# Sums of the second projection's weights computed beside the first projection and kept in DRAM; its products accumulate in two PSUM banks with ScalarE reading in between

## The chip, the cores and the metric

One core of one Trainium2 chip runs the whole program. The metric is device time in microseconds (us) of one execution. Engines: TensorE (PE; its weight loads are shown apart as PEld), VectorE (DVE), ScalarE (ACT), GpSimd (POOL), and SyncE (SP), which here only issues DMAs. Each engine runs its own instruction stream in order and meets the others at semaphores: a wait holds everything that stands behind it in that stream.

## The reference, cut to what matters

Two layers over 2048 prompt rows and 32 sample rows (2080 columns in all), model width 1024. Each layer projects the normed rows with one combined weight, mixes, gates and projects back:

```python
for l in range(DEPTH):
    h_p = rmsnorm(y_p, norm_pre[l]); h_s = rmsnorm(y_s, norm_pre[l])
    mk_p, mv_p = mem_kv(mem_prompt, mem_norm[l], w_mem_kv[l])
    if l % 2 == 0:   # forgetting attention, paged cache for the sample rows
        q, k, v, lf, xq_p, g_p = split_fox(h_p @ fox_w_in, fox_b_f)
        mix_p = fox_prompt(q, k, v, lf)
    else:            # multi-scale pooling
        u_p, xq_p, g_p = split_pool(h_p @ pool_w_in)     # 1024 x 3072
        mix_p = multiscale_pool(u_ext_p, arange(t), pool_w_group, pool_scale)
    y_p = y_p + rmsnorm(gated_out(mix_p, mem_attend(xq_p, mk_p, mv_p), g_p, w_out[l]), norm_post[l])
```

The change concerns `h @ pool_w_in` of layer 1, and what is prepared for it during `h @ fox_w_in` of layer 0.

## The kernel before

**The stages.** `project_pass` is the first projection: 82 column tiles of 128 (41 tiles of `fox_w_in` for the first half of the rows, then the same 41 for the second). In the first half a tile is three chunks of 352 columns of rows, each of 24 matmuls (8 k-tiles, three terms: high*high, high*low, low*high). Attention and the first output projection follow, then `strassen_pass` (line 455), the second projection, then the last output projection.

**The second projection.** It works on 12 pairs of column tiles for each of 3 groups of rows, 36 jobs in all, each by Strassen's scheme in Winograd's form: 7 products instead of 8. A product is 12 matmuls (4 k-tiles, three terms) over 336 or 352 columns. Of the 7 weight operands three are quarters of the weight (A11, A12, A22) and four are sums of quarters (S1 to S4). POOL makes the four sums of each job (`weight_sum`, line 592) from the quarters that `load(q)` brings (1 MB, line 556). ACT rounds each operand to its high part (`high`, L738) and DVE subtracts to get the low part (`low`, L645), three products ahead. The products go into three PSUM banks. `evict` on ACT reads A11 into `part` (L758) and A12 into the output (L763); `combine` on DVE (L679) does five additions per job.

**Order of the work around it.** A `Work` is a side job with a step list for each engine and a plan of due times. `Beside.advance(at)` (line 123) emits, inside each engine's stream, every step that is due at position `at`; the unit of `at` is one tile in `project_pass`, one job in `strassen_pass`. Each engine calls it at the same positions, so a side step stands at a fixed place between the main instructions. In `project_pass` a position is a quarter of a chunk: tile 4, chunk 0, last quarter is 4.33.

**What the steps of the prediction touch.** On SP, `load(t + 2)` of the weights stands in chunk 0 of tile t, `store(t - 1)` in chunk 1 of tile t. The staging buffer of the outputs, `z_st`, holds two tiles: ACT's eviction of tile t waits for the store of tile t - 2 (line 418). PE has two banks for the chunks and waits for the eviction of the one before the last (line 362). The side job `kv` (`memory_rows`, plan (1.6, 0), (9, 15), (17, 30)) loads eight weight tiles for each layer through SP (L1349), splits them on DVE (L1412, L1414) and multiplies on PE (L1437 to L1439), one weight tile every half tile of the pass. On POOL, `project_pass` begins with line 311, `beside.advance(EARLY)`, and then a loop of 128 iterations that each read a page number and issue one 4 KB DMA (L313 to L320). Only after the wait at line 320 does it call `beside.advance(0)` and walk through the positions.

Of the kernel before, what the change touches and what calls it, by code (L numbers as in the profile page):

```python
# [15 lines left out]
P = 128  # L16
# [140 lines left out]
def project_pass(nc, tag, const, banks, w, halves, columns, zT, bufs, rows, works, past_gates=None, left=None):  # L157
# [33 lines left out]
    with ExitStack() as s:  # L191
# [117 lines left out]
        def _(pool):  # L309
            beside = Beside(works, "pool", pool)  # L310
            beside.advance(EARLY)
            if past_gates:
                pool.dma_start(ptab[:, :], page_table.rearrange("(o b) n -> o (b n)", o=1)).then_inc(pt_in, 16)  # L313
                pool.wait_ge(pt_in, 16)
# [5 lines left out]
                pool.wait_ge(past_in, 16 * DB * PAGES)  # L320
# [125 lines left out]
def strassen_buffers(nc, stack, tag):  # L446

    shapes = [("t_hi", [P, 7, KT // 2, Group.WIDEST], F32R), ("t_lo", [P, 7, KT // 2, Group.WIDEST], F32R),
              ("w_raw", [P, 2, KT, 2 * P], F32), ("w_sum", [P, 4, KT // 2, P], F32),
              ("w_hi", [P, 4, KT // 2, P], F32R), ("w_lo", [P, 4, KT // 2, P], F32R),  # L450
              ("z_st", [P, 2, 2, 2 * Group.WIDEST], F32), ("part", [P, 3, Group.WIDEST], F32)]
    return [stack.enter_context(nc.sbuf_tensor(f"{n}_{tag}", shape, dt)) for n, shape, dt in shapes]


def strassen_pass(nc, tag, banks, w, groups, columns, zT, bufs, raw, tmp, later, rows, works):
# [13 lines left out]
    t_hi, t_lo, w_raw, w_sum, w_hi, w_lo, z_st, part = bufs  # L469
    NP, NG, KH, R, Q = len(columns) // 2, len(groups), KT // 2, 4, 2  # L470
    N = NG * NP * 7
    A11, S2, S3, A12, S1, A22, S4 = range(7)
    FIRST_USE = {S1: 0, S2: 1, S3: 2, S4: 3}
    BUILT = [[0, 1, 2, 3, 4, 5, 6] if g == 0 else [0, 2, 3, 1, 4, 5, 6] for g in range(NG)]
    BUILD_AT = [1, 3, 4, 5, 5, 6, 7]
    with ExitStack() as s:
        c = Core(nc, s, tag)
        w_in = [c.sem(f"w_loaded{u}") for u in range(2)]
        sum_d, whi_d, wlo_d = c.sem("w_sums"), c.sem("w_hi_done"), c.sem("w_lo_done")
# [4 lines left out]
        w_v = w.rearrange("(k p) n -> p k n", p=P)  # L484
# [19 lines left out]
        def quarter(q, tile, kh):  # L504
            return w_raw[:, q % 2, KH * kh:KH * (kh + 1), tile * P:(tile + 1) * P]

        def stationary(m):

            q, i = divmod(m, 7)
            if i in FIRST_USE:  # L510
                n = (S1, S2, S3, S4).index(i)
                return w_sum[:, n, :, :]
            return quarter(q, *{A11: (0, 0), A12: (0, 1), A22: (1, 1)}[i])
# [10 lines left out]
        def accumulator(m):  # L524

            q, i = divmod(m, 7)
            role = "ABCADCD"[i]
            return banks[{"A": 0, "B": 1 + q % 2, "C": 2 - q % 2, "D": 1 + q % 2}[role]]

        def slots():  # L530
            for n in range(N):
                for half in range(Q):
                    yield n, *divmod(n, 7), half, (n + (half + 1) / Q) / 7

        def builds(n):

            q, i = divmod(n, 7)
            out = []
            if q == 0:
                out += [(0, x) for x in range(7) if x == i + 1]  # L540
            for qq, at in ((q, i), (q - 1, i + 7)):
                if qq >= 0 and (qq + 1) % NP == 0 and (qq + 1) // NP < NG:
                    out += [((qq + 1) // NP, x) for x in range(7) if BUILD_AT[x] == at]
# [4 lines left out]
        def _(sp):  # L548
            beside = Beside(works, "sp", sp)

            def load(q):
                if q >= 2:
                    sp.wait_ge(wlo_d, 7 * (q - 2) + A22 + 1)
                    sp.wait_ge(sum_d, 4 * (q - 1))
                col = columns[2 * (q % NP)][0]
                sp.dma_start(w_raw[:, q % 2, :, :], w_v[:, :, col:col + 2 * P]).then_inc(w_in[q % 2], 16)

            def store(q, tile):
                row, g = columns[2 * (q % NP) + tile][1], q // NP
                if gated(q):  # L560
                    sp.wait_ge(silu_d, gated_before(q) + 2 - tile)
                else:
                    sp.wait_ge(dve_d, 5 * q + 5 - tile)
# [2759 lines left out]
```

## Time and profile before

| | us |
|---|---|
| three runs | 3430.72, 3435.37, 3435.74 |
| median | 3435.37 |
| the profiled execution | 3434.42 |
| its span | 3432.6 |
| first projection with its side work | about 0 to 1300 |
| attention and first output projection | about 1300 to 2311 |
| second projection with its side work | about 2311 to 3100 |
| rest and last output projection | about 3100 to 3432.6 |

PE is busy for 3208.1 us, 93% of the span; DVE for 46%, ACT 36%, POOL 22%. The span is cut in 40 slices of 86 us; a digit is the busy share of a slice in tenths, and PEclk is the clock that TensorE was granted, in tenths of full speed.

### The profile page before, as it was taken

How to read it: one execution, taken by the hardware profiler on the slowest of the kernel's cores; microseconds unless marked ns; L12 is line 12 of the kernel's file. 1: busy time of each engine (PE TensorE's matmuls, PEld its weight loads, DVE VectorE, ACT ScalarE, POOL GpSimd, SP SyncE). 2: the span in 40 equal slices, each digit the busy share in tenths (PEclk: the TensorE clock that was granted, in tenths of full speed). 3: DMA queues.
4: the chain of work that ended last, by engine and by line, in shares of the span. 5: the costliest groups of instructions: out<-in, count | busy, mean ns of one | idle time of the engine just before them, and what ended most of it. 6: DMA issues, size and time to landing. Idle time of an engine off the chain costs nothing. (4 is left out here: it accounts for less than half of the span.)

```text
span 3432.6 us, 53641 instructions
## 1 busy us (share of the span) xinstructions
PE 3208.1 (93%) x19865; PEld 2781.0 (81%) x19865; DVE 1576.7 (46%) x2934; ACT 1247.2 (36%) x2411; POOL 764.1 (22%) x922
## 2 busy tenths in 40 slices
PE   7999999999999999999999999987988988776999
PEld 7999999777777777788888888876978887674887
DVE  4232223232333226555555543327766786775332
ACT  4112232223222225455656641215553544322211
POOL 3310000001111112333334310004442453441000
PEclk9999999999999999999999999998999999997999
DMA  5435443679999854422322234414744433556431
GB/s 158 139 115 163 145 119 108 191 251 301 309 313 317 262 175 127 158 87 81 95 84 84 92 123 141 131 58 161 264 145 138 157 131 133 177 183 198 143 108 55
DMA packets 417761, 542.04 MB, mean 158 GB/s; under 512 B 53383, under 2 KB 300744, under 8 KB 416079
## 3 DMA queue, kind: packets, MB, share of 16 engines
q1 hardware_dynamic: 394663, 470.90, 43.4%
q0 software_dynamic: 22848, 67.78, 6.0%
q8 instruction: 160, 2.62, 0.3%
q14 instruction: 90, 0.74, 0.1%
HBM read 408.96 MB, written 129.99 MB: 157 GB/s over the span
## 5 line engine op out<-in xcount | busy, mean ns | idle before, releaser
L719 PE MATMUL bank<-t_hi_p,w_hi_p 128*128 128x352 f32 (+1 forms) x1008 | 338.0, 335 | 66.5 <-DVE t_lo_p L650 22.8
L719 PE MATMUL bank<-t_lo_p,w_hi_p 128*128 128x352 f32 (+1 forms) x1008 | 332.2, 330 | 0.0
L719 PE MATMUL bank<-t_hi_p,w_lo_p 128*128 128x352 f32 (+1 forms) x1008 | 331.9, 329 | 0.0
L2306 PE MATMUL bank<-w_hi_o,b_hi_o 128*128 128x512 f32 x782 | 305.7, 391 | 16.5 <-DVE w_lo_o L2232 16.5
L395 PE MATMUL bank<-h00hi,w_hi_p 128*128 128x352 f32 x960 | 317.4, 331 | 4.0 <-DVE h00lo L1522 3.1
L395 PE MATMUL bank<-h00hi,w_lo_p 128*128 128x352 f32 x960 | 309.3, 322 | 0.0
L395 PE MATMUL bank<-h00lo,w_hi_p 128*128 128x352 f32 x960 | 309.1, 322 | 0.0
L2307 PE MATMUL bank<-w_hi_o,b_lo_o 128*128 128x512 f32 x782 | 305.3, 390 | 0.0
L2308 PE MATMUL bank<-w_lo_o,b_hi_o 128*128 128x512 f32 x782 | 305.2, 390 | 0.0
L1192 PE MATMUL bank<-pT_fa,v_fa 128*128 128x256 f32 x1092 | 272.1, 370 | 4.4 <-issue 2.4
L395 PE MATMUL bank<-h01hi,w_hi_p 128*128 128x512 f32 x640 | 267.2, 417 | 0.0
L719 PEld LDWEIGHTS bank<-t_hi_p,w_hi_p 128*128 128x128 f32 x1008 | 198.7, 197 | 78.2 <-issue 76.7
L395 PE MATMUL bank<-h01hi,w_lo_p 128*128 128x512 f32 x640 | 251.6, 393 | 0.0
L395 PE MATMUL bank<-h01lo,w_hi_p 128*128 128x512 f32 x640 | 250.6, 392 | 0.0
L2752 DVE COPY kT_sf<-bank 128x512 f32<-128x512 f32 x128 | 88.6, 692 | 348.0 <-PE bank L2680 348.0
L422 ACT ACTIVATE z_st_p<-bank 128x352 f32<-128x352 f32 (+2 forms) x202 | 104.5, 518 | 369.2 <-PE bank L395 367.3
L601 POOL TENSOR_TENSOR w_sum_p<-w_raw_p 128x512 f32<-128x512 f32 x72 | 110.4, 1534 | 571.3 <-DMA w_raw_p<-in_pool_w_in 309.5
L1231 ACT COPY pT_fa<-bank 128x512 f32<-128x512 f32 (+2 forms) x320 | 162.7, 519 | 183.7 <-PE bank L1207 182.2
L1192 PEld LDWEIGHTS bank<-pT_fa,v_fa 128*128 128x128 f32 x1092 | 191.2, 191 | 26.3 <-issue 4.0
L719 PEld LDWEIGHTS bank<-t_lo_p,w_hi_p 128*128 128x128 f32 x1008 | 198.0, 196 | 1.2
L719 PEld LDWEIGHTS bank<-t_hi_p,w_lo_p 128*128 128x128 f32 x1008 | 197.8, 196 | 0.0
L2721 ACT COPY kT_sf<-bank 128x512 f32<-128x512 f32 x128 | 74.9, 585 | 319.0 <-PE bank L2680 319.0
(396 smaller groups left out, 7102.3 us busy)
## 6 DMA issues: line engine op xcount, KB each, us to landing
k_raw_sf<-in_cache_fox_k SPq DMA_DIRECT2D x128, 512.0 KB, 5.3
v_raw_sf<-in_cache_fox_v POOLq DMA_DIRECT2D x128, 512.0 KB, 5.9
w_raw_p<-in_fox_w_in SPq DMA_DIRECT2D x80, 512.0 KB, 4.9
w_raw_p<-in_pool_w_in SPq DMA_DIRECT2D x36, 1024.0 KB, 5.3
z<-z_st_p SPq DMA_DIRECT2D x64, 512.0 KB
b_raw_o<-bT SPq DMA_DIRECT2D x32, 768.0 KB, 6.3
z<-z_st_p SPq DMA_DIRECT2D x48, 352.0 KB, 2.6
out<-tok_p SPq DMA_DIRECT2D x64, 256.0 KB, 4.1
```

The source lines that it names most:

```text
L395: last = nc.tensor.matmul(bank[:, 0:width], wt[:, u, k, :], h[:, k, at0:at0 + width], start=(m == 0), stop=(m == MM - 1))
L422: nc.scalar.activation(z_st[0:rows_t, t % 2, at0:at0 + width], bank[0:rows_t, 0:width], tiles[t][2]).then_inc(z_read, 1)
L601: nc.gpsimd.tensor_tensor(w_sum[:, n, :, :], a, b, op).then_inc(sum_d, 1)
L719: last = nc.tensor.matmul(bank[:, 0:wd], st, mv, start=(m == 0 and i in (A11, S2, S3, S1)), stop=(m == 3 * KH - 1), skip_group_check=True)
L1192: last = nc.tensor.matmul(OUT[J % 2][0][:, c0:QW], vn, pT[:, J % 2, n, c0:QW], start=(n == 0), stop=(n == QB * (j + 1) - 1))
L1231: nc.scalar.copy(pT[:, J % 2, 4 * p:4 * p + nk, a * P:(a + 1) * P], T_BANKS[g % 2][:, 0:nk * P].rearrange("p (n q) -> p n q", q=P)).then_i ...
L2306: nc.tensor.matmul(bank(t, half)[:, :], bh, w_hi, start=(k == 0), stop=False)
L2307: nc.tensor.matmul(bank(t, half)[:, :], bl, w_hi, start=False, stop=False)
L2308: last = nc.tensor.matmul(bank(t, half)[:, :], bh, w_lo, start=False, stop=(k == NK - 1))
L2721: nc.scalar.copy(kT[:, s // 2 % 2, 0:4, s % 2 * P:(s % 2 + 1) * P], T_BANKS[0][:, :].rearrange("p (h n) -> p h n", h=4)).then_inc(ka_d, 1)
L2752: nc.vector.tensor_copy(kT[:, s // 2 % 2, 4:8, s % 2 * P:(s % 2 + 1) * P], T_BANKS[1][:, :].rearrange("p (h n) -> p h n", h=4)).then_inc(k ...
```

## The change

During the first half of the first projection a new side job, `weight_sums`, computes the sums of `pool_w_in`. Its plan is (2, 0), (40, 50). It goes through 24 units (12 pairs of column tiles, two k-tiles of each half at a time). For each, SP issues four loads of 128 KB, POOL makes four sums of 128x256, and SP waits for them and stores all seven operands (0.9 MB) to the DRAM tensor `ws`; the wait and the store are a step of their own, the one after the loads. In the second projection `load` brings the seven operands of a job from `ws` (1.8 MB) in place of the quarters, and POOL's `weight_sum` is gone. A11, S2, S3 and A22 accumulate in one bank, which ACT reads after A11, S2, S3 and A22; the copy after A11 goes into the other bank, where A12 is accumulated on it. S1 and S4 accumulate in a third bank, and DVE adds it twice a job to what ACT read. S4 of a job moves behind A11 of the next one. The load of a job is issued one product group later, and the plan of the pooling side job shifts by 0.4. The page table's load uses the loop's semaphore, since one is needed elsewhere.

```diff
-            pt_in, past_in = c.sem("page_table_loaded"), c.sem("past_gates_loaded")
+            past_in = c.sem("past_gates_loaded")
...
-                pool.dma_start(ptab[:, :], page_table.rearrange("(o b) n -> o (b n)", o=1)).then_inc(pt_in, 16)
-                pool.wait_ge(pt_in, 16)
+                pool.dma_start(ptab[:, :], page_table.rearrange("(o b) n -> o (b n)", o=1)).then_inc(past_in, 16)
+                pool.wait_ge(past_in, 16)
...
-                pool.wait_ge(past_in, 16 * DB * PAGES)
+                pool.wait_ge(past_in, 16 + 16 * DB * PAGES)
...
+A11, S2, S3, A12, S1, A22, S4 = range(7)
+def weight_sums(nc, stack, tag, base, w, pairs, ws, plan):
+    KH, KC = KT // 2, 2
+    NC = KH // KC
+    c = Core(nc, stack, tag)
+    st = nc.alloc_sbuf_tensor_at(f"st_{tag}", [P, 7, KC, P], F32, offset=base)
+    a21 = nc.alloc_sbuf_tensor_at(f"a21_{tag}", [P, KC, P], F32, offset=base + 4 * 7 * KC * P)
+    q_in, sum_d, out_d = c.sem("quarters_loaded"), c.sem("sums_ready"), c.sem("sums_stored")
+    units = [(q, n) for q in range(len(pairs)) for n in range(NC)]
+    NU = len(units)
+    STEPS = 2 * NU + 2
+    w_v = w.rearrange("(k p) n -> p k n", p=P)
+    def sp(sp):
+        for i in range(STEPS):
+            u = (i - 1) // 2
+            if i % 2 and u < NU:
+                q, n = units[u]
+                if u:
+                    sp.wait_ge(out_d, 16 * u)
+                for kind, tile, kh in ((A11, 0, 0), (A12, 0, 1), (A22, 1, 1), (None, 1, 0)):
+                    dst = a21[:, :, :] if kind is None else st[:, kind, :, :]
+                    k, col = KH * kh + KC * n, pairs[q] + tile * P
+                    sp.dma_start(dst, w_v[:, k:k + KC, col:col + P]).then_inc(q_in, 16)
+            if i % 2 == 0 and i:
+                u = i // 2 - 1
+                q, n = units[u]
+                sp.wait_ge(sum_d, 4 * (u + 1))
+                sp.dma_start(ws[q, :, :, KC * n:KC * (n + 1), :], st[:, :, :, :]).then_inc(out_d, 16)
+            if i == STEPS - 1:
+                sp.wait_ge(out_d, 16 * NU)
+            yield
+    def pool(pool):
+        for i in range(STEPS):
+            u = (i - 1) // 2
+            if i % 2 and u < NU:
+                pool.wait_ge(q_in, 64 * (u + 1))
+                for n, (to, a, b, op) in enumerate(((S1, a21[:, :, :], st[:, A22, :, :], ALU.add),
+                                                    (S3, st[:, A11, :, :], a21[:, :, :], ALU.subtract),
+                                                    (S2, st[:, S1, :, :], st[:, A11, :, :], ALU.subtract),
+                                                    (S4, st[:, A12, :, :], st[:, S2, :, :], ALU.subtract))):
+                    if n >= 2:
+                        pool.wait_ge(sum_d, 4 * u + (1 if n == 2 else 3))
+                    nc.gpsimd.tensor_tensor(st[:, to, :, :], a, b, op).then_inc(sum_d, 1)
+            yield
+    return Work(STEPS, plan, dict(sp=sp, pool=pool))
...
+    NJ = NG * NP
+    N = NJ * 7
+    jobs = []
+    for q in range(NJ):
+        jobs += [(q, A11)] + ([(q - 1, S4)] if q else []) + [(q, S2), (q, A12), (q, S3), (q, S1), (q, A22)]
+    jobs.append((NJ - 1, S4))
+    place = {job: n for n, job in enumerate(jobs)}
+    BUILT, FREED = [A11, S2, A12, S3, S1, A22, S4], [1, 3, 4, 5, 6, 7, 9]
...
+            if i in (S1, S4):
+                return banks[2][:, 0:width(q)]
+            return banks[(q + (i == A12)) % 2][:, 0:width(q)]
...
-                    sp.wait_ge(wlo_d, 7 * (q - 2) + A22 + 1)
-                    sp.wait_ge(sum_d, 4 * (q - 1))
-                col = columns[2 * (q % NP)][0]
-                sp.dma_start(w_raw[:, q % 2, :, :], w_v[:, :, col:col + 2 * P]).then_inc(w_in[q % 2], 16)
+                    sp.wait_ge(wlo_d, place[q - 2, S4] + 1)
+                sp.dma_start(w_raw[:, q % 2, :, :, :], ws[q % NP]).then_inc(w_in[q % 2], 16)
...
-            for n in range(4):
-                weight_sum(0, n)
+            token_sum(0, A22)
...
+                if i not in (S1, S4):
...
+                dve.wait_ge(act_d, 5 * q + (4 if i == S1 else 2))
...
+                nc.vector.tensor_tensor(z_st[:, u, tile, wd:2 * wd], part[:, u, tile, 0:wd], accumulator(q, i), ALU.add).then_inc(dve_d, 1)
...
-                        pe.wait_ge(act_d, 2 * q)
-                    elif i == A12:
-                        pe.wait_ge(act_d, 2 * q + 1)
-                    elif i in (S2, S3) and q:
-                        pe.wait_ge(dve_d, 5 * (q - 1) + (4 if i == S2 else 5))
-                    elif i in (S1, A22, S4):
-                        pe.wait_ge(dve_d, 5 * q + {S1: 1, A22: 2, S4: 3}[i])
+                        pe.wait_ge(act_d, 5 * (q - 1) + 3)
+                    if i == S2:
+                        pe.wait_ge(act_d, 5 * q + 1)
+                    if i == A12:
+                        pe.wait_ge(act_d, 5 * q + 1)
+                    if i == S3:
+                        pe.wait_ge(act_d, 5 * q + 2)
+                    if i == A22:
+                        pe.wait_ge(act_d, 5 * q + 4)
+                    if i == S1 and q:
+                        pe.wait_ge(dve_d, 2 * q)
+                    if i == S4:
+                        pe.wait_ge(dve_d, 2 * q + 1)
...
+                    last = nc.tensor.matmul(bank, st, mv, start=(m == 0 and i in (A11, S1)),
...
+                        nc.tensor.matmul(banks[q % 2][:, wd:wd + more], st, mv[:, 0:more], start=False, stop=False, skip_group_check=True)
...
+                act.wait_ge(z_done, m + 1)
                 if i == A11:
-                    act.wait_ge(z_done, m + 1)
                     if q:
-                        act.wait_ge(dve_d, 5 * (q - 1) + 1)
-                    nc.scalar.copy(part[:, 0, 0:wd], bank[:, 0:wd]).then_inc(act_d, 1)
-                if i == A12:
-                    act.wait_ge(z_done, m + 1)
+                        act.wait_ge(act_d, 5 * q)
+                    nc.scalar.copy(accumulator(q, A12), accumulator(q, i)).then_inc(act_d, 1)
+                if i in (S2, S3):
                     if q >= 2:
-                        act.wait_ge(z_out[q % 2], stored(q - 2))
-                    nc.scalar.activation(z_st[:, q % 2, 0, 0:wd], bank[:, 0:wd], func(q)).then_inc(act_d, 1)
+                        act.wait_ge(dve_d, 2 * (q - 2) + 2)
+                    nc.scalar.copy(part[:, u, 0 if i == S2 else 1, 0:wd], accumulator(q, i)).then_inc(act_d, 1)
+                if i in (A12, A22):
+                    if q >= 2 and i == A12:
+                        act.wait_ge(z_out[u], stored(q - 2))
+                    nc.scalar.activation(z_st[:, u, 0 if i == A12 else 1, 0:wd], accumulator(q, i), func(q)).then_inc(act_d, 1)
...
+    POOL_TILES = [(D + i * P, D + i * P, ACT.Copy) for i in range(XH)] + [(D + XW + D + i * P, D + XW + D + i * P, ACT.Silu) for i in range(XH)]
+    POOL_TILES += [(i * P, i * P, ACT.Copy) for i in range(KT)] + [(D + XW + i * P, D + XW + i * P, ACT.Silu) for i in range(KT)]
+    ws = scratch("ws", (len(POOL_TILES) // 2, P, 7, KT // 2, P))
...
+                sums = weight_sums(nc, sems, "ws", chunk0.base + 4 * 2 * D, pool_w_in, [t[0] for t in POOL_TILES[::2]], ws, [(2, 0), (40, 50)])
...
+                             [making, norm, kv, sample, gates, fox, prompt, late, head, sums], (page_table, cache_logf, past, ptab), left)
...
-                                 [(31.6, 0), (33.4, 12), (34.4, 14), (35.4, 16), (35.99, 17)],
+                                 [(31.6, 0), (33.8, 12), (34.8, 14), (35.8, 16), (35.99, 17)],
```

## Rows read from the trace of the kernel before

**Rows 1.** The page: PE's busy tenths in 40 slices.
```profile
PE   7999999999999999999999999987988988776999
```

**Rows 2.** Windows of two stages: length, busy us (count) by engine, PEclk, DMA share, GB/s.
```profile
0.00:1300.00 1300.00, 1269.16 (x9299) 1084.31 (x9300) 394.15 (x679) 350.03 (x673) 162.91 (x300) 1.00 0.64 203
...
2311.00:3100.00 789.00, 660.83 (x4052) 622.67 (x4052) 576.65 (x806) 354.99 (x679) 331.70 (x238) 0.93 0.51 164
```

**Rows 3.** Timeline of POOL, 0 to 300 us: start, duration, engine, line, operation, [idle before].
```profile
11.55 0.54 POOL L318 DMA_DIRECT2D past<-in_cache_fox_logf  x1 [1.00 <-issue]
...
214.91 0.53 POOL L318 DMA_DIRECT2D past<-in_cache_fox_logf  x1 [0.99 <-issue]
272.79 0.95 POOL L1930 MEMSET qx_sm<- 128x1024 f32 x1 [57.35 <-DMA out<-kv_mk]
```

**Rows 4.** Timeline of SP's queue, 69 to 90 us.
```profile
69.64 1.28 SPq L1349 DMA_DIRECT2D raw_mk<-in_w_mem_kv  x2
72.28 0.38 SPq L256 DMA_DIRECT2D w_raw_p<-in_fox_w_in  x1
81.17 0.80 SPq L266 DMA_DIRECT2D z<-z_st_p  x2
85.87 4.06 SPq L1349 DMA_DIRECT2D raw_mk<-in_w_mem_kv  x2
89.97 0.43 SPq L256 DMA_DIRECT2D w_raw_p<-in_fox_w_in  x1
```

**Rows 5.** Timeline of PE around 105 us.
```profile
104.69 0.32 PE L395 MATMUL bank<-h00lo,w_hi_p 128*128 128x352 f32 x1
104.85 0.32 PE L395 MATMUL bank<-h00hi,w_lo_p 128*128 128x352 f32 x1
105.01 0.39 PE L1437 MATMUL bank<-w_hi_mk,mT_hi_mk 128*128 128x512 f32 x1
```

**Rows 6.** Timeline of DVE, 91 to 93 us: one weight tile of the side job split.
```profile
91.05 0.70 DVE L1412 CAST w_hi_mk<-raw_mk 128x1024 fp32r<-128x1024 f32 x1 [1.48 <-PE bank L1439]
91.78 1.22 DVE L1414 TENSOR_TENSOR w_lo_mk<-raw_mk,w_hi_mk 128x1024 fp32r<-128x1024 f32 x1
```

**Rows 7.** DMA issues, 0 to 640 us: KB each, median us from issue to landing.
```profile
raw_mk<-in_w_mem_kv SPq DMA_DIRECT2D x16, 512.0 KB, 4.1
...
past<-in_cache_fox_logf POOLq DMA_DIRECT2D x128, 4.0 KB, 2.4
```

**Rows 8.** Source line 1137, POOL: duration ns min/median/max, first and last start.
```profile
L1137 POOL TENSOR_TENSOR dg_fa<-ident_const,rr_fa x64: 605/612/625, 1432.2 to 2002.8; 128x256 f32<-128x256 f32 x64
```

**Rows 9.** Windows of 20 us, columns as in Rows 2.
```profile
80.00:100.00 20.00, 20.00 (x120) 19.00 (x119) 11.17 (x13) 4.22 (x7) 7.30 (x13) 1.00 0.48 146
...
120.00:140.00 20.00, 20.00 (x115) 18.84 (x114) 5.85 (x6) 1.39 (x3) 6.73 (x12) 1.00 0.36 104
```

**Rows 10.** Window after the barrier ahead of the second projection, columns as in Rows 2.
```profile
2320.00:2340.00 20.00, 9.05 (x36) 8.40 (x36) 17.06 (x13) 9.99 (x13) 12.51 (x6) 0.59 0.15 46
```

**Rows 11.** PE's waits, 2315 to 3100 us: us in total, times, longest.
```profile
PE bank L719 <- DVE t_lo_p L650: 22.8, 2, 18.1
PE bank L719 <- DVE z_st_p L679: 22.8, 10, 10.1
PE bank L3054 <- DVE mix_pm L3124: 22.1, 7, 7.5
PE bank L719 <- DVE part_p L679: 14.7, 4, 5.6
```

**Rows 12.** Source line 645, DVE's low parts of the weights, columns as in Rows 8.
```profile
L645 DVE TENSOR_TENSOR w_lo_p<-w_sum_p,w_hi_p x144: 675/693/3294, 2329.9 to 3085.6; 128x512 fp32r<-128x512 f32 x144
L645 DVE TENSOR_TENSOR w_lo_p<-w_raw_p,w_hi_p x108: 677/968/3515, 2321.1 to 3078.0; 128x512 fp32r<-128x512 f32 x108
```

**Rows 13.** Groups by line, whole span: busy us, mean ns of one, idle before.
```profile
L645 DVE TENSOR_TENSOR w_lo_p<-w_sum_p,w_hi_p 128x512 fp32r<-128x512 f32 x144 | 129.1, 897 | 48.6 <-ACT w_hi_p L738 47.0
...
L645 DVE TENSOR_TENSOR w_lo_p<-w_raw_p,w_hi_p 128x512 fp32r<-128x512 f32 x108 | 115.5, 1070 | 38.9 <-ACT w_hi_p L738 35.9
```

**Rows 14.** Source lines 679 and 758, the additions and ACT's read, columns as in Rows 8.
```profile
L679 DVE TENSOR_TENSOR z_st_p<-part_p,bank x108: 479/507/523, 2349.0 to 3096.6; 128x352 f32<-128x352 f32 x72, 128x336 f32<-128x336 f32 x36
...
L758 ACT COPY part_p<-bank x36: 418/442/453, 2331.2 to 3075.9; 128x352 f32<-128x352 f32 x24, 128x336 f32<-128x336 f32 x12
```

**Rows 15.** Waits of all engines, 2315 to 3100 us, columns as in Rows 11.
```profile
ACT d_hi_pm L3072 <- DVE dd_pm L3106: 36.4, 6, 10.5
```

**Rows 16.** DMA issues, 2315 to 3100 us, columns as in Rows 7.
```profile
w_raw_p<-in_pool_w_in SPq DMA_DIRECT2D x36, 1024.0 KB, 5.3
```

More of the change, by code:

```diff
@@ L502, in strassen_pass @@
         rows.built = lambda eng, g: eng.wait_ge(tlo_d, 7 * (g + 1))
-        def quarter(q, tile, kh):
-            return w_raw[:, q % 2, KH * kh:KH * (kh + 1), tile * P:(tile + 1) * P]
         def stationary(m):
[L509 to L513, printed above, removed]
+            q, i = jobs[m]
+            return w_raw[:, q % 2, i, :, :]
         def h(g, kh, ch):
@@ L532, in slots @@
                 for half in range(Q):
-                    yield n, *divmod(n, 7), half, (n + (half + 1) / Q) / 7
+                    yield n, *jobs[n], half, (n + (half + 1) / Q) / 7
         def builds(n):
[L537 to L543, printed above, removed]
+            out = [(0, n + 1)] if n < 6 else []
+            for g in range(1, NG):
+                at = n - place[g * NP - 1, A11]
+                if at in FREED:
+                    out.append((g, FREED.index(at)))
             return out
@@ L572, in _ @@
             for n, q, i, half, at in slots():
-                if half == 0 and i == 3 and q + 2 < NG * NP:
-                    load(q + 2)
-                if half == 1 and q and i in (0, 1):
-                    store(q - 1, 1 - i)
+                if half == 0 and i == A11 and 1 <= q < NJ - 1:
+                    load(q + 1)
+                if half == 1 and q and i in (S2, S3):
+                    store(q - 1, 1 if i == S2 else 0)
                 g, p = divmod(q, NP)
-                if half == 0 and p == NP - 3 and i == 0 and g + 1 < NG:
+                if half == 0 and p == NP - 3 and i == A11 and g + 1 < NG:
                     sp.wait_ge(tlo_d, 7 * (g + 1))
@@ L718, in _ @@
                     mv = (t_lo if term == 1 else t_hi)[:, i, k, 0:wd]
-                    last = nc.tensor.matmul(bank[:, 0:wd], st, mv, start=(m == 0 and i in (A11, S2, S3, S1)),
+                    last = nc.tensor.matmul(bank, st, mv, start=(m == 0 and i in (A11, S1)),
                                             stop=(m == 3 * KH - 1), skip_group_check=True)
+                    if m == 0 and i == A11 and q + 1 < NJ and width(q + 1) > wd:
+                        more = width(q + 1) - wd
+                        nc.tensor.matmul(banks[q % 2][:, wd:wd + more], st, mv[:, 0:more], start=False, stop=False, skip_group_check=True)
                 if half == Q - 1:
@@ L749, in build @@
+                if i in (S2, S3, S1) and g == 0:
+                    act.wait_ge(tsum_v, {S3: 1, S1: 2, S2: 3}[i])
+                elif i in (S2, S3, S1, A22):
+                    act.wait_ge(tsum_p, 1 + (4 * (g - 1) + {S3: 1, S1: 2, S2: 3, A22: 4}[i] if g else 0))
                 nc.scalar.copy(t_hi[:, i, :, 0:wd], moving(g, i)).then_inc(thi_d, 1)
             def evict(m):
-                q, i = divmod(m, 7)
-                wd, bank = width(q), accumulator(m)
+                q, i = jobs[m]
@@ L782, in _ @@
                         build(g, x)
-                elif i == 6:
-                    gate(q, 1)
-                elif i == 0 and q:
-                    gate(q - 1, 0)
+                elif q and i in (A11, A12):
+                    gate(q - 1, 1 if i == A11 else 0)
                 beside.advance(at)
-            gate(NG * NP - 1, 0)
+            gate(NJ - 1, 1)
+            gate(NJ - 1, 0)
             beside.rest()
@@ L3294, in decoder_step @@
                                  lambda sp, g, ch: rows.landed(sp, NP * chunk_group(ch) + XP + UP + g), after(ends_b, 2))
-            strassen_pass(nc, "p1", banks, pool_w_in, GROUPS, tiles, z1, bufs, raw1, tmp1, later, rows, [norm, sample, new, front, back, mixing])
+            strassen_pass(nc, "p1", banks, ws, GROUPS, tiles, z1, bufs, raw1, tmp1, later, rows, [norm, sample, new, front, back, mixing])
         nc.all_engine_barrier()
```

118 lines of the change are left out of this document (39 added, 79 removed).

## The prediction

> **What bounds the kernel now.** I read the slices of the page first: PE is at 9 tenths almost everywhere, and the dips lie in the last third [rows 1]. The windows by stage say how much there is to gain or lose. The first projection has PE busy for 1269.16 of 1300 us at full clock; whatever holds PE there adds to the end, one for one. The second has 660.83 of 789 us, so 128.2 us idle, and a granted clock of 0.93 [rows 2]. PE's four longest waits in that stage all end on DVE: the additions of `combine` (22.8 and 14.7 us), the low parts of the rows at the start (22.8), the pooling mix (22.1) [rows 11]. DVE is busy for 576.65 us of the stage, but part of that is stretched: one low part takes 675 ns at best, 897 and 1070 on average [rows 12, 13], and POOL is busy beside it for 331.70 us [rows 2], two thirds of it with the sums that the change takes out.
>
> The question that decides is another one: what stands ahead of the new steps in the streams of SP and POOL. POOL's timeline shows the loop over 128 pages from 11.55 us (the second issue) to its last issue at 214.91; one iteration every 1.54 to 1.67 us (20 us by 13 and by 12 of them [rows 9]). Nothing else of POOL runs until 272.79 [rows 3]. By the code, the first side step on POOL can only be emitted behind that loop and its wait.
>
> **Part one: the sums in the first projection.** The plan (2, 0), (40, 50) makes step i due at position 2 + 0.76(i + 1). Step 1, the four loads of unit 0, is due at 3.52. Step 2 on SP, the wait for unit 0's four sums and the store, is due at 4.28 and stands at 4.33, tile 4, chunk 0, last quarter. SP gets there just after the weight load of tile 6, which it issues at 72.28 [rows 4]. POOL makes these sums in its step 1, behind the loop. The loop's last DMA is issued at 214.91 and lands some 2.4 us later [rows 3, 7], so POOL starts at about 217.9. A sum of 128x256 is bounded by the 612 ns of a POOL operation of that size [rows 8] and by twice that, if DVE stretches it as the low parts are stretched; I take 0.7 us, and with the two waits between them four make 3.1. SP is released at 221.
>
> So SP stands still from 73 to 221. What is queued behind its wait: the output store of tile 3 (issued at 81.17 before), the side job's third weight tile (first of the two at 85.87), the weights of tile 7 (89.97) [rows 4], and everything later. Who needs them first: PE multiplies the side job's third weight tile at position 5.55, and the trace shows that step at 105.01 [rows 5]. DVE would wait for the same load one step before. ACT's eviction of tile 5 would wait for the store of tile 3, and PE would meet that at chunk 2 of tile 5, a little later. So PE stops at 105.0. The three stops release together.
>
> When it goes on: after 221 SP issues the 0.9 MB store of the sums (0.4 us), two stores of outputs (0.8), and the side job's load (0.35), so at 222.6. That load lands after 4.1 us if it has the engines for itself [rows 7]; with 1.2 MB of stores ahead of it on the same queue up to 9. I take 7, hence 229.6; DVE splits in 1.9 us [rows 6]; PE starts at 231.5. That is 126.5 us of standing. After a stop the clock is low: in the first 20 us after the barrier it is 0.59 [rows 10]. I add 3 us for the first matmuls at that pace, since PE's 9.05 busy us in that row lose 0.41 of the clock. The stop costs 130 us; bounds 118 (load at 4.1, no low clock, loop quicker with the queues idle) and 145.
>
> POOL's own rate could also move the release. Beside 11.17 us of DVE work in 20 us the loop does 13 iterations, beside 5.85 us it does 12 [rows 9]: DVE is not what stretches them. The Trainium skill says otherwise of such DMAs: its page SBUF — State Buffer, section SBUF: two separate sides, has GpSimd unable to write the descriptors of its DMAs while VectorE holds the port pair that they share. By that rule an idle VectorE, which the stop brings, would speed the loop up; at one iteration per 1.54 us from 105 us on, POOL would be some 6 us earlier and the result 3526. By the rows the loop stays as it is, and the sum goes by them.
>
> The rest of part one: POOL's other 92 sums (some 65 us) lie beside 162.91 us of work in 1300 [rows 2]. SP's 23 further waits for sums stand 0.76 tile behind the loads that feed them, some 13 us (the weights of tiles 6 and 7 are issued 17.7 us apart [rows 4]), against some 3 us of landing and 3 of sums. 12.6 MB of loads and 22 MB of stores are added to 264 MB that this stage moves at a DMA share of 0.64 [rows 2], most of it later than tile 40. Cover for this is the lead of one tile of the weight loads; without it a late load would cost its landing, 5 us. I take 3 us; bounds 0 and 15.
>
> **Part two: the second projection.** Removed: 144 sums on POOL; three of five additions per job on DVE, 108 x 0.507 = 54.8 us [rows 14]; the stretch of the low parts, at most 244.6 - 252 x 0.68 = 73 us of DVE time [rows 12, 13]. DVE falls from 577 to about 460 us. Added on ACT: three reads a job, 108 x 0.442 = 47.7 us [rows 14], one of them into a bank, which no row shows; 355 us become about 403 of 789, beside PE. Moved: PE's waits. Of the 37.5 us for additions [rows 11] I let 30 go. But three points a job (S2 behind the copy of A11, S3 behind the read of S2, A22 behind the read of S3) now have only one product between them and ACT, where one did on DVE; and ACT stands for up to 10.5 us behind DVE in the pooling phase [rows 15]. I price this at 12 us, between 0 and the 36.4 of that row. The other 90.7 us of idle time (128.2 - 37.5), most of them behind a DVE that has a fifth less to do, give 16. The loads are 1.8 MB instead of 1 MB (5.3 us [rows 16], so about 9) and have four product times, 12 us and more, before ACT wants them: hidden, except the first of the stage, +3. The clock was at 0.93 because of the idle stretches; a quarter of them gone gives back a quarter of 0.07 x 661, some 10, of which I take 4. Sum: -30 + 12 - 16 + 3 - 4 = -35. Bounds: +15 (the reads' price at its upper end and no relief) and -75 (all 37.5, half the other waits, the clock).
>
> **The sum.** 3434.4 + 130 + 3 - 35 = 3532.4. The profiled execution lies 1 us under the median of the runs, which is less than their spread of 5.
>
> **The rivals.** (a) The block is not met: SP's first wait for sums does not stand until 221, since the sums of unit 0 are there when SP comes. It decides at one point: POOL would have to leave the page loop before 73 us, or SP to reach the wait after 218. For it: only that I read the due times from the code. Against it: the loop's rows. Time: 3434 + 3 - 35 = 3402. This is the rival on the other side. (b) The block is longer: once released, SP meets the wait for the store of unit 0 and then for unit 1's sums within a tile and a half, ahead of loads of `kv` and of tiles 8 and 9; each costs landing plus sums, about 10 us, if PE has caught up. For it: all its buffers are at their limit after the stop. Against it: PE has one and a half tiles of work. Time: some 3555. (c) The block as forecast, but ACT becomes the pace of the second projection, since four reads of one bank stand behind its side work: +15 in place of -35, 3582. For it the 36.4 us of ACT behind DVE [rows 15], against it ACT's share of 45%. (d) The gain outweighs the block: it would take more than 133 us of a stage that has 128 idle; 1 in 100.
>
> **How the numbers follow.** Forecast 3532, chance 0.68; (a) 0.08, (b) 0.12, (c) 0.10, others 0.02. The range takes the block from 118, the second projection from -70 (3485) up to (c) (3582); only (a) and the far ends are left out. A measurement of this kernel tells about 0.2% from no change. Slower by more than that 0.92, faster 0.07 (case (a)), the same 0.01.
>
> **What the profile after would show.** Right: PE idle from about 105 to 230 us, so a dip in the second and third slice of the page; SP waiting once for some 148 us on POOL's sum; the first new POOL operation at about 218. In the second projection 144 fewer POOL operations, low parts near 0.7 us, waits of PE on ACT's reads in place of `combine`, the stage some 35 us shorter. Wrong: PE at 9 tenths through 100 to 230 us would fell part one; a second projection as long as before, with PE waiting on ACT, part two.

## The result

The changed kernel takes 3519.8 us (median of 4 runs, 3516.9 to 3521.9) against 3435.4 for the kernel before: 1.0248 times as long, 95% interval 1.0231 to 1.0266. The forecast was 3532, range 3485 to 3582. The profiled execution has a span of 3515.3 us, 82.7 us over the one of before.

The page of the changed kernel, PE's slices (now 88 us each) and its granted clock, answers [rows 1]: the second slice is almost empty, the third less than half full.

```profile
PE   7149999999999999999999999997998899885999
...
PEclk9669999999999999999999999998999999997999
```

The barriers at the ends of the first projection, of attention with the first output projection, and of the second projection split the difference. They also set the stages right: in the kernel before, the first projection ends at 1424.1 us and not at about 1300, and the second lasts until 3132.5 and not 3100. Over its whole length the second projection has PE idle for 142.8 us; the 128.2 of the forecast are those of the shorter window. Source view of the three barriers, first the kernel before, then the changed one (the last two numbers are the start):

```profile
L3246 SPq DRAIN  x1: 7/7/7, 1424.1 to 1424.1; - x1
...
L3256 SPq DRAIN  x1: 7/7/7, 2314.2 to 2314.2; - x1
...
L3296 SPq DRAIN  x1: 7/7/7, 3132.5 to 3132.5; - x1
```

```profile
L3289 SPq DRAIN  x1: 7/7/7, 1555.7 to 1555.7; - x1
...
L3299 SPq DRAIN  x1: 7/7/7, 2442.5 to 2442.5; - x1
...
L3338 SPq DRAIN  x1: 7/7/7, 3215.9 to 3215.9; - x1
```

So: first projection +131.6 us, attention 886.8 instead of 890.1 (-3.3), second projection 773.4 instead of 818.3 (-44.9), the rest -0.7. In the ten other kernels below, whose attention code is the same, that stage took 887.3 to 890.5 us, so I take the -3.3 for scatter. The second projection scatters too: in the six kernels that share the changed kernel's code for it, it took 771.1 to 777.4 us.

**The stop.** Timeline of SP's queue in the changed kernel. It answers [rows 4]; the weights of tile 6 are issued, and the next issue comes 142 us later:

```profile
73.68 0.47 SPq L1388 DMA_DIRECT2D raw_mk<-in_w_mem_kv  x1
74.19 0.43 SPq L256 DMA_DIRECT2D w_raw_p<-in_fox_w_in  x1
215.92 0.67 SPq L489 DMA_DIRECT2D ws<-st_ws  x1
...
218.43 2.26 SPq L1388 DMA_DIRECT2D raw_mk<-in_w_mem_kv  x2
```

Timeline of POOL, answering [rows 3]: the last issue of the page loop, and the first four sums right behind it.

```profile
211.07 0.54 POOL L318 DMA_DIRECT2D past<-in_cache_fox_logf  x1 [0.99 <-issue]
213.01 0.72 POOL L505 TENSOR_TENSOR st_ws<-a_ws,st_ws 128x256 f32<-128x256 f32 x1 [1.41 <-DMA past<-in_cache_fox_logf]
213.70 0.71 POOL L505 TENSOR_TENSOR st_ws<-st_ws,a_ws 128x256 f32<-128x256 f32 x1
214.38 1.51 POOL L505 TENSOR_TENSOR st_ws<-st_ws 128x256 f32<-128x256 f32 x2
```

Timeline of DVE and then of PE, answering [rows 5, 6]. In brackets stand the idle time before and what ended it.

```profile
224.27 0.69 DVE L1451 CAST w_hi_mk<-raw_mk 128x1024 fp32r<-128x1024 f32 x1 [134.45 <-DMA raw_mk<-in_w_mem_kv]
225.00 1.23 DVE L1453 TENSOR_TENSOR w_lo_mk<-raw_mk,w_hi_mk 128x1024 fp32r<-128x1024 f32 x1
```

```profile
105.10 0.32 PE L395 MATMUL bank<-h00hi,w_lo_p 128*128 128x352 f32 x1
...
226.28 0.79 PE L1476 MATMUL bank<-w_hi_mk,mT_hi_mk 128*128 128x512 f32 x1 [120.87 <-DVE w_lo_mk L1453]
226.87 0.63 PE L1477 MATMUL bank<-w_hi_mk,mT_lo_mk 128*128 128x512 f32 x1
227.30 0.63 PE L1478 MATMUL bank<-w_lo_mk,mT_hi_mk 128*128 128x512 f32 x1
```

The chain reads backwards: PE waits for a weight tile of the side job, DVE for its load, SP has that load behind its wait for a sum, and POOL has the sum behind the page loop.

**The second projection.** Windows of that stage (length, busy us and count by engine in the order PE, PEld, DVE, ACT, POOL; PEclk, DMA share, GB/s), before and after:

```profile
2314.00:3133.00 819.00, 676.20 (x4088) 633.35 (x4088) 598.01 (x826) 358.12 (x682) 342.88 (x246) 0.92 0.51 164
```

```profile
2443.00:3216.00 773.00, 665.13 (x4089) 628.00 (x4089) 487.57 (x718) 398.71 (x796) 118.77 (x102) 0.93 0.62 210
```

PE's idle time falls from 142.8 to 107.9 us. Its busy time for the same matmuls falls by 11.1 us, beside a granted clock that goes from 0.92 to 0.93. DVE has 110 us less to do. Waits of the changed kernel in that stage, answering [rows 11] (total, times, longest):

```profile
PE bank L3093 <- DVE mix_pm L3163: 31.0, 10, 5.6
PE bank L751 <- DVE t_lo_p L683: 23.3, 3, 19.2
...
PE bank L751 <- ACT bank L795: 5.9, 2, 3.0
...
PE bank L751 <- ACT part_p L799: 4.5, 3, 2.6
...
PE bank L751 <- DVE z_st_p L705: 0.8, 2, 0.4
```

The 37.5 us behind additions are down to 0.8. ACT's reads bring 10.4 (the two rows that end on ACT), where before PE waited for none of them. ACT's copy from bank to bank, which no row of before showed, costs the same as the copy to SBUF [rows 14]:

```profile
L795 ACT COPY bank<-bank x36: 423/437/473, 2458.2 to 3151.4; 128x352 f32<-128x352 f32 x24, 128x336 f32<-128x336 f32 x12
```

### The profile page after: what moved, and what is told of

The parts are those of the page before. It is cut to its first block and busy times, and to the rows that moved or that the text cites. A ratio compares the mean times of both kernels' runs of the same rounds, so it can differ in the third digit from the quotient of the medians.

```text
span 3515.3 us, 53585 instructions
## 1 busy us (share of the span) xinstructions
PE 3197.7 (91%) x19866; PEld 2775.5 (79%) x19866; DVE 1469.9 (42%) x2826; ACT 1288.7 (37%) x2525; POOL 615.9 (18%) x874
## 5 line engine op out<-in xcount | busy, mean ns | idle before, releaser
L678 DVE TENSOR_TENSOR w_lo_p<-w_raw_p,w_hi_p 128x512 fp32r<-128x512 f32 x252 | 201.6, 807 | 155.0 <-ACT w_hi_p L771 150.9
L395 PEld LDWEIGHTS bank<-h00hi,w_hi_p 128*128 128x128 f32 x960 | 182.1, 190 | 13.2 <-issue 5.4
```

The lines of the kernel that those rows point to most:

```text
L395: last = nc.tensor.matmul(bank[:, 0:width], wt[:, u, k, :], h[:, k, at0:at0 + width], start=(m == 0), stop=(m == MM - 1))
L678: nc.vector.tensor_tensor(w_lo[:, m % R, :, :], stationary(m), w_hi[:, m % R, :, :].bitcast(F32), ALU.subtract).then_inc(wlo_d, 1)
```

## The experiments

### The stop: late, mid and halfloop

The theory says that the stop is the time from PE running out until POOL leaves the page loop, plus the refill behind it (13 us in the changed kernel, from the first sum to PE). The rival says that the sums have a price of their own, wherever they stand. Three kernels move one end or the other. `late` and `mid` change one line:

```diff
-                sums = weight_sums(..., ws, [(2, 0), (40, 50)])
+                sums = weight_sums(..., ws, [(13, 0), (40, 50)])     # late
+                sums = weight_sums(..., ws, [(7, 0), (40, 50)])      # mid
```

> The changed kernel with the plan of the weight sums begun at position 13 instead of 2, so that SP's first wait for a sum stands behind the moment (about 213 us) when POOL leaves the page loop. Theory (SP waits on POOL, POOL is in the page loop): the stop of PE between 105 and 226 us is gone, 120.9 us of idle and some 2.5 us of low clock, time 3396 (3388 to 3405), under the kernel before. Rival (the sums cost the same wherever they stand, by their DMA traffic or by POOL): within 10 us of 3519.8.

Measured: 3401.7 us, 0.9914 of the kernel before (0.9897 to 0.9930). The first projection ends at 1433.8 us, 121.9 sooner than in the changed kernel. The stop is gone and the kernel is faster than before.

> The changed kernel with the plan begun at position 7: SP's first wait for a sum stands at 9.0. Theory: SP stands from tile 8's end on, PE goes on until ACT cannot evict tile 10 (chunk 2 of tile 10, about 180 us) and resumes some 8 us after POOL leaves the loop, about 221 us: a stop of some 40 us, time 3438 (3425 to 3452). Rival (a price that does not depend on the place): 3520.

Measured: 3449.8 us (one run), at the upper end of the forecast. The stop is 51.0 us, not 41. PE stopped where it was forecast, at 180.7, but went on at 231.68. Timelines of PE and ACT:

```profile
231.68 0.66 PE L395 MATMUL bank<-h00hi,w_hi_p 128*128 128x352 f32 x1 [50.98 <-ACT z_st_p L422]
```

```profile
173.10 0.47 ACT L422 ACTIVATE z_st_p<-bank 128x352 f32<-128x352 f32 x1 [3.35 <-PE bank L395]
228.95 1.06 ACT L1406 ACTIVATE xn_mk<-x_mk 128x1024 f32<-128x1024 f32 x1 [55.38 <-DMA x_mk<-in_mem_prompt]
```

Here the step that held ACT was not the store of an older tile but the side job's load of the memory rows, which SP also had behind its wait. It landed at 229, and ACT's eviction stood behind the two squares that need it. The theory holds. The refill was under-priced: 8 us were forecast from the end of the loop (213) to PE (221), and from the loop's last issue at 212.95 it took 18.7.

> The changed kernel with the page loop of 64 iterations instead of 128; the gate pages of the last four sample sequences are taken from the cache in four plain DMAs, not by the page table, so their gates are other data. Plan of the sums as changed, (2, 0). Theory: POOL leaves the loop about 98 us sooner, near 115 us, PE stands from 105 to about 129 us, time 3423 (3413 to 3433). Rival (the wait ends for another reason than the loop, for instance on the quarters' loads): the stop stays at 121 us, 3520.

```diff
-                for b in range(DB):
+                for b in range(DB // 2):
                     with pool.Fori(0, PAGES) as n:
 ...
+                for b in range(DB // 2, DB):
+                    pool.dma_start(past[:, b, 0:PAGES, :], logf_cache[b * PAGES:(b + 1) * PAGES, :, :].rearrange("o p h -> p o h")).then_inc(past_in, 16)
```

This kernel issues only half of the loop's small DMAs and brings the other pages in four plain ones, without the page table. Measured: 3424.9 us (one run), as forecast. PE stands 27.4 us on the same wait as in the changed kernel. The first sum on POOL:

```profile
119.14 0.72 POOL L507 TENSOR_TENSOR st_ws<-a_ws,st_ws 128x256 f32<-128x256 f32 x1 [2.53 <-DMA past<-in_cache_fox_logf]
```

The first sum came 93.9 us sooner (119.1 instead of 213.0) and the stop was 93.5 us shorter, with the plan of the sums untouched. Moved from both ends, the stop follows; the rival is out.

### What the sums cost where they are now: sumsonly, afterzero and pause

> The kernel before with the weight sums made and stored, plan from position 13, but not used: the second projection is unchanged and makes its own sums. It prices the 12.6 MB of loads, the 22 MB of stores and the 96 sums by themselves. Theory: the first projection grew by 131.6 us in the change, of which the stop and its low clock are 123.4; the other 8 are these: 3443 (3437 to 3448). Rival (they are wholly hidden and the 8 us belong to the stop): 3435.

Measured: 3443.3 us, 1.0035 of before (1.0020 to 1.0049); the first projection ends at 1434.3, 10.2 us later. The price is real, but it is not spread over the stage as traffic would be. PE has one new wait, 8.8 us near 300 us (8.9 in `late`). Timelines of POOL, of ACT and of SP in `late`:

```profile
296.06 0.72 POOL L505 TENSOR_TENSOR st_ws<-a_ws,st_ws 128x256 f32<-128x256 f32 x1 [8.81 <-DMA a_ws<-in_pool_w_in]
...
298.89 0.95 POOL L1969 MEMSET qx_sm<- 128x1024 f32 x1
```

```profile
299.93 0.31 ACT L2026 ACTIVATE qx_sm<-q_raw_sm 128x128 f32<-128x128 f32 x1 [11.81 <-POOL qx_sm L1969]
```

```profile
296.78 0.59 SPq L1950 DMA_DIRECT2D gate_sm<-z  x1
```

POOL's clearing of a tile of the sample side job stood at 272.79 before [rows 3]. It is due at position 17.7 and now stands behind a unit of sums, whose loads SP issues at 292 only. ACT waits for the tile 11.8 us, and its evictions stand behind. It is the same pattern as the stop, in small.

A second step of the same side job is late with it. ACT's step needs SP's loads too, of which `gate_sm` is the later. In the kernel before, SP issued it at 289.45 us, and ACT's step stood here:

```profile
292.40 0.31 ACT L1987 ACTIVATE qx_sm<-q_raw_sm 128x128 f32<-128x128 f32 x1 [3.78 <-DMA gate_sm<-z]
```

There ACT went on 2.95 us after the load was issued. By the same distance the load of `late`, issued 7.3 us later, would have held ACT until about 299.7 (an estimate), even with the tile cleared in time; it went on at 299.93. So the view names POOL, but both queues were late by nearly the same time, and no run here delays POOL's alone. (SP's load alone does hold ACT, in the changed kernel itself; that follows below.) I tried to avoid the wait by beginning the sums behind position 17.7:

> The changed kernel with the plan of the sums from position 18.6. With the plan from 13 (3401.7) and in the kernel that only adds the sums (3443.3) PE waits 8.9 us once near 300 us: POOL's clearing of the sample queries' tile, due at 17.7, stands in POOL's stream behind sums whose quarters SP loads late, ACT waits for that tile and PE for ACT. Theory: behind position 17.7 the sums no longer stand ahead of it: 3401.7 - 8.5 = 3393 (3388 to 3398). Rival (the 10 us of the first projection are DMA traffic, spread over it, or come from closer steps, now 0.43 tile apart): 3402 or more.

Measured: 3423.4 us. That failed, by 22 us against `late` and 30 against the forecast. The wait near 300 us is gone, but PE now waits 20.7 us in eleven pieces for ACT's evictions, and the first projection ends at 1459.0. Of the 34.9 us over the kernel before, 22 are idle time of PE. The other 13 are longer busy time for the same 9953 matmuls (1400.2 us instead of 1387.2): between 400 and 700 us, where nearly all of these waits stand, the granted clock is 0.95 to 0.97, where it was 0.98 to 1.00. SP's waits between 300 and 700 us in this kernel, and between 200 and 700 us in `late`:

```profile
SPq L489 <- POOL st_ws L505: 106.5, 22, 8.0
SPq L484 <- DMA ws<-st_ws: 46.0, 19, 5.7
```

```profile
SPq L489 <- POOL st_ws L505: 63.6, 17, 8.2
...
SPq L484 <- DMA ws<-st_ws: 30.9, 14, 4.7
```

SP loads, waits for the sums, stores and waits for the store in turn; with steps 0.43 of a tile apart it stands 152 us in these two waits instead of 95, and the output stores behind them come late. ACT's waits in this kernel between 300 and 700 us show them; in `late` ACT waits for an output store once in this stretch, 4.0 us:

```profile
ACT tok_p L414 <- DMA out<-tok_p: 56.5, 16, 7.4
...
ACT z_st_p L422 <- DMA z<-z_st_p: 41.7, 5, 11.2
```

Two changes were mixed in this kernel, the place and the spacing. `pause` separates them: it keeps the spacing of `late` and leaves position 17.7 free.

```diff
-                sums = weight_sums(..., ws, [(2, 0), (40, 50)])
+                sums = weight_sums(..., ws, [(13, 0), (16.8, 7), (17.9, 7), (41, 50)])
```

> The changed kernel with the plan of the sums (13, 0), (16.8, 7), (17.9, 7), (41, 50): after the page loop, with three units done and none begun while POOL's clearing of the sample queries' tile is due (17.7), and with steps 0.54 of a tile apart as from 13, not 0.43 as in afterzero (3423.4). Theory 1 (of the 10 us that the sums cost the first projection, 8 are that one tile waiting behind sums in POOL's stream) and theory 2 (what afterzero lost was steps too close for load, sums and store in turn on SP): PE has no wait near 300 us, the first projection ends near 1426, time 3393 (3389 to 3398). Rival (afterzero lost by leaving position 17.7 alone, or the pause costs more than it frees): 3400 or more.

Measured: 3389.4 us, 0.9870 of before (0.9853 to 0.9886), the best of all and as forecast. POOL clears the tile in time, and SP issues `gate_sm` at 288.94 us. POOL's timeline:

```profile
276.21 1.56 POOL L505 TENSOR_TENSOR st_ws<-st_ws 128x256 f32<-128x256 f32 x2
277.70 0.95 POOL L1969 MEMSET qx_sm<- 128x1024 f32 x1
296.95 0.74 POOL L505 TENSOR_TENSOR st_ws<-a_ws,st_ws 128x256 f32<-128x256 f32 x1 [18.29 <-DMA a_ws<-in_pool_w_in]
```

The first projection ends at 1423.5 us, against 1424.1 without any sums. SP still stands 88.1 and 22.8 us in the two waits, but PE does not wait behind them: the price is not SP's standing itself, it is the store or load that comes too late by it. The 34.6 MB of traffic and the 96 sums cost nothing there; all of the +131.6 us were places in two queues.

The shift of the pooling side job's plan, which is a part of the change, was taken back alone, in a kernel that is otherwise `afterzero`.

> As afterzero, with the plan of the pooling side job as it was before the change (33.4, 34.4, 35.4 instead of 33.8, 34.8, 35.8). Theory: that shift is no part of the gain; the stores of a job's rows come one or two products later in the new order, so the old plan makes SP and DVE wait some us: 0 to +6 us against afterzero. Rival (the shift costs, since work is pushed behind the last product): 3 to 8 us less.

Measured: 3424.7 us against 3423.4 for `afterzero`; the second projection takes 774.0 us in both. The shifted plan of the pooling side job makes no difference that these runs can tell.

### The second projection: oldacc, poolsums and idlesums

The change does two things there. Each was run alone.

> Sums made in the first projection (plan from 13), stored and loaded as in the change, but with the products, banks, additions and job order of the kernel before: five additions a job on DVE. Against sumsonly (3443.3; second projection 817 us) it shows what taking POOL's sums out of the second projection is worth by itself; the change's second projection is 771 to 773 us. Theory (most of the gain is the waits on additions that leave DVE): -15 from the relief of DVE, time 3428 (3418 to 3436). Rival (most of the gain is the relief of DVE from POOL, since the additions were late because the low parts were stretched): 3405 or less.

```diff
         def stationary(m):
             q, i = divmod(m, 7)
-            if i in FIRST_USE:
-                n = (S1, S2, S3, S4).index(i)
-                return w_sum[:, n, :, :]
-            return quarter(q, *{A11: (0, 0), A12: (0, 1), A22: (1, 1)}[i])
+            return w_raw[:, q % 2, i, :, :]
```

Measured: 3405.9 us, 37.4 under `sumsonly`. My forecast of 3428 missed by 22; the rival's figure, 3405 or less, is met within 1 us.

> No sums in the first projection; in the second the new products, banks, job order and ACT's reads, with the four sums of a job made by POOL as before. It is the other half of the change by itself, against the kernel before (3433 to 3435). Theory: -25, time 3409 (3400 to 3420), the waits on additions gone and those on ACT in their place. Rival (relief of DVE from POOL is what counts; ACT's reads wait as the additions did): 3428 or more.

```diff
+                if half == 0 and i in (A12, S3, S1, A22) and q + 1 < NJ:
+                    weight_sum(q + 1, (A12, S3, S1, A22).index(i))
```

Measured: 3412.2 us, 0.9939 of before (0.9923 to 0.9956), 21 us less and near the forecast of 3409. Windows of the second projection in `oldacc` and in `poolsums`:

```profile
2323.00:3104.00 781.00, 670.10 (x4088) 629.96 (x4088) 532.28 (x826) 358.43 (x682) 121.35 (x102) 0.93 0.60 208
```

```profile
2316.00:3107.00 791.00, 672.57 (x4089) 631.51 (x4089) 560.32 (x718) 398.16 (x796) 341.17 (x246) 0.93 0.53 170
```

From barrier to barrier the stage takes 818.3 us before, 780.5 with stored sums alone (-37.8), 791.7 with the new accumulation alone (-26.6), and 771.1 with both, in `late` (-47.2; in the other five kernels with both, 773.4 to 777.4, so -41 to -45). Together they give 17 to 23 us less than the sum of the two. My reading, which no run tests by itself: both relieve DVE, and what one has freed the other cannot free again.

Two readings are left for the 37.8: the operands are there earlier, or DVE is faster without POOL beside it.

> As oldacc (sums from DRAM, old products and additions, 3405.9), but POOL again makes four sums a job in the second projection at the old places; their results go to a tile that nobody reads, and only SP's load of a later job waits for them. Theory (DVE is slowed by POOL's sums themselves: low parts 897 to 1070 ns with them, 796 without): low parts back near 950 ns, second projection back near 815 us, time 3440 (3430 to 3446). Rival (oldacc won by having its operands early, not by an idle POOL): 3406 to 3412.

```diff
+                nc.gpsimd.tensor_tensor(w_sum[:, :, :], w_raw[:, q % 2, a, :, :], w_raw[:, q % 2, b, :, :], ALU.add).then_inc(sum_d, 1)
```

Measured: 3451.8 us, 1.0058 of before (1.0041 to 1.0074), 45.9 over `oldacc` and 6 over the upper end of the forecast; the stage takes 823.8 us. DVE's low parts by line, in `oldacc` and in `idlesums` (busy us, mean ns, idle before):

```profile
L680 DVE TENSOR_TENSOR w_lo_p<-w_raw_p,w_hi_p 128x512 fp32r<-128x512 f32 x252 | 200.0, 796 | 99.7 <-ACT w_hi_p L771 93.1
```

```profile
L695 DVE TENSOR_TENSOR w_lo_p<-w_raw_p,w_hi_p 128x512 fp32r<-128x512 f32 x252 | 238.9, 952 | 90.9 <-ACT w_hi_p L786 85.9
```

Sums that nobody reads take back all of the gain. The operands come from DRAM in both kernels and are not waited for more: ACT waits for a load of them once, 14.0 us at the start of the stage, against 14.3 in `oldacc`. SP waits for the unused sums once, 14.3 us, also at the start; before it waited so once too, 12.4 us. So the gain was the idle POOL. Why the stage is 5.5 us longer than before stays open; it is no more than the scatter of this stage in kernels with the same code.

## Why the prediction was right, and where it was off

**The place of the stop: right.** SP stopped behind the weight load of tile 6, PE at the side job's third weight tile, at 105.1 us (forecast 105.0), on DVE, on that load. **Its end: 5 us early.** The first sum was at 213.0 instead of 217.9, SP was released at 215.9 instead of 221, PE at 226.3 instead of 231.5. So the stop was 120.9 us instead of 126.5. Two sizes were off. The loop's last issue came at 211.07 us instead of 214.91. And its DMA landed sooner: the wait after it ended 1.4 us after the issue was over. The part behind the release was as priced: 10.4 us against 10.5. The low clock cost 12 matmuls at 0.43 us instead of the 0.23 they took before, 2.4 us against 3. Sum 123.3 against 130.

**The loop's pace: 3.8 us sooner, where the sum had nothing.** The prediction kept the loop as it was. The Trainium skill, page SBUF — State Buffer, section SBUF: two separate sides, would have it faster with VectorE idle, and I worked that out as 6 us. Of the 3.8 us, 1.0 was there before PE stopped: the iteration that began at 100.66 us before began at 99.62, when SP's queue had been silent since 74 us. The estimate itself was off as well: 66 iterations at 1.54 us from 105.27 on would end 8.0 us sooner. But 5.2 of these 8.0 stay in the changed kernel, with every other engine idle. From 110 to 135 us most iterations take 1.69 us in both kernels, and one later on takes 4.3 us or more. That is also why the windows of [rows 9] had 13 and 12 iterations.

The stop emptied the DMA queues and idled DVE together, but the kernel before has rows that part the two. DVE rests from 148.7 to 160.9 us, and in that time the loop has two long iterations, 1.78 and 1.81 us, beside four stores of SP (issued from 154.21 on) and one load of it (159.74). Beside DVE's operations from 146.73 to 148.69 the iterations take 1.54 and 1.53, and two stores of SP at 147.15 do not lengthen them either. Timelines of POOL and of SP:

```profile
148.87 0.53 POOL L318 DMA_DIRECT2D past<-in_cache_fox_logf  x1 [0.99 <-issue]
...
156.79 0.53 POOL L318 DMA_DIRECT2D past<-in_cache_fox_logf  x1 [1.25 <-issue]
...
160.13 0.54 POOL L318 DMA_DIRECT2D past<-in_cache_fox_logf  x1 [1.28 <-issue]
```

```profile
154.21 3.69 SPq L1354 DMA_DIRECT2D out<-kv_mk  x4
159.74 0.39 SPq L256 DMA_DIRECT2D w_raw_p<-in_fox_w_in  x1
```

Both long iterations stand beside SP's DMAs and neither beside DVE's work, so these rows do not show what the skill's rule says. For the rest of the 3.8 us the cause is not shown.

**The rest of the first projection: 8.3 us instead of 3.** The prediction's 3 us were for traffic and late loads, and a late load is what it was. Once the stop is over PE waits one time on ACT, 4.0 us. Timelines of SP and ACT in the changed kernel:

```profile
414.65 1.04 SPq L1950 DMA_DIRECT2D gate_sm<-z  x1
```

```profile
419.21 0.31 ACT L2026 ACTIVATE qx_sm<-q_raw_sm 128x128 f32<-128x128 f32 x1 [6.88 <-DMA gate_sm<-z]
```

It is the step of the sample side job that holds ACT in `late`, but here POOL's clearing was over at 410.3, and ACT waited for SP's load alone, which took 4.6 us from its issue to ACT's step, where it took 3.0 before. Behind the wait the granted clock is 0.64 from 420 to 428 us, which costs some 2.9 us (an estimate: 8 us at a clock 0.36 too low). Wait and clock are 6.9 of the 8.3 us; the rest is not traced. What the prediction left out is the next step of another side job behind the new ones in SP's stream, and in `late` in POOL's too. That is what the rule of each queue that a step is moved past asks for; I had applied it to SP's first wait only. Rival (b), a longer block by more waits right behind the release, did not occur: between 226.3 and 416 us the view of PE's waits lists none.

**The second projection: -44.9 instead of -35.** By terms: waits on additions -36.7 (forecast -30), waits on ACT's reads +10.4 (+12), other idle time -8.6 (-16 + 3), busy time through the clock -11.1 (-4). (The windows are cut to whole microseconds, so the terms add up to 46.0.) That the busy time fell through the clock is read from the two clocks, no run isolates it. Two terms were missed by about 7 us each: the waits on additions, and the clock, of which I had let only 4 of the 10 us come back; the other idle time gave 4 less than forecast. That the terms came out near does not make them prices of causes. The prediction gave the relief of DVE from POOL 16 us. Alone it is worth 37.8, and added to the new accumulation about 18 (791.7 to 773.4); the new accumulation is worth 26.6 alone and about 7 added to the relief (780.5 to 773.4). A wait named for an addition is the queue in front of it on DVE, and that queue is shorter in every place once DVE is faster. In `oldacc`, PE's waits on additions fall only from 37.5 to 28.2, and the rest of the gain is spread over its other waits and its busy time.

**The sum.** The span grew by 131.6 - 3.3 - 44.9 - 0.7 = 82.7 us; the forecast had 130 + 3 - 35 = 98. The misses are 7 us for the stop and 10 for the second projection on one side, and 5 for the rest of the first on the other, which by luck hides a part of them. Rival (a), no block, fell with the timeline; `late` gives its time, 3401.7 against 3402, but the closeness is luck: its first projection grew by 9.7 us instead of 3, and its second fell by 47.2 instead of 35. Rival (c) fell with ACT's 10.4 us.

## What to carry to other kernels

Before a side job is added, write down for each engine what stands ahead of its first step in that engine's stream, with the time at which it ends; a wait of SP on POOL can last as long as POOL's longest piece of work, whatever the sums themselves take. Then do the same for every step of the other side jobs that now stands behind a new one. When a good change comes out slower, look for a few long waits before judging it: here the same code with another plan for one side job is 1.3% faster than the kernel before instead of 2.5% slower.

## What the runs showed of the hardware

POOL's additions slow DVE's subtractions of two SBUF operands to 952 ns a piece, against 796 without them, even when nobody reads what POOL writes, and in this stage that was worth 43 us (780.5 to 823.8), more than three of five additions taken from DVE (26.6 us alone). The median piece takes 693 ns with and without them; the mean moves because more pieces are long. ACT's copy from one PSUM bank to another takes 437 ns at the median, its copy to SBUF 442 before and 452 in the changed kernel. After 121 us of standing TensorE's first twelve matmuls of 512 columns came 0.43 us apart, at a granted clock of 0.51, which is the lower of its two levels (1.2 of 2.4 GHz); the next 8.6 us had 1.00. Short waits lower it too: behind the one wait of 4.0 us it was 0.50 from 420 to 424 us, and in `afterzero` eleven waits of under 4 us each, 20.7 us in all, went with 13 us of longer busy time.

A loop of small DMAs issued from POOL took 1.53 us an iteration in most places and 1.69 in one stretch, whether the other engines worked or stood; longer single iterations of 1.8 us stood beside DMAs of SP.
